# RWKV scan: a tile's decays, keys and receptances are loaded ahead of another tile's output gate

### What does this kernel compute?

```python
def rwkv7_time_mix(x, ...):
    ...                       # r, k, v, decay, a and the output gate g from x
    def step(S, inp):
        r_t, w_t, k_t, v_t, kk_t, b_t = inp
        sa = jnp.einsum('bhij,bhj->bhi', S, -kk_t)
        S = (S * w_t[:, :, None, :] + sa[..., None] * b_t[:, :, None, :]
             + v_t[..., None] * k_t[:, :, None, :])
        y = jnp.einsum('bhij,bhj->bhi', S, r_t)
        return S, y
    _, y = lax.scan(step, S0, xs)
    ...                       # group norm of y over each head
    y = y * gn_g.astype(f32) + gn_b.astype(f32)
    bonus = jnp.sum(r_h * k_h * r_k.astype(f32), axis=-1, keepdims=True) * v_h
    y = (y + bonus.reshape(B, T, C)).astype(x.dtype)
    return (y * g) @ w_o
```

### What does the change do?

SyncE's loop over the tiles issued the gate of tile m - 2 at the end of iteration m, behind the values of tile m and ahead of the decays of tile m + 1. Now iteration m issues the gate of tile m - 3 behind the keys and receptances of tile m and ahead of its values. The gate of tile 5 is then loaded behind the loop, and `load_gate` itself, with its wait on the gated tile before, is as it was.

```diff
                 sp.wait_ge(S["rk_made"], m)
                 sp.dma_start(IN_K, spill[K_][:, m]).then_inc(S["k_loaded"], 16)
                 sp.dma_start(IN_R, spill[R_][:, m]).then_inc(S["r_loaded"], 16)
+                if m >= 3:
+                    load_gate(m - 3)
                 if m >= 2:
                     sp.wait_ge(S["dve_jobs"], OUT["bonus", m - 2][1])
                     sp.wait_ge(S["act_jobs"], OUT["vT", m - 1][1])
                 sp.wait_ge(S["v_spilled"], 64)
                 sp.dma_start(rw("v", m), spill[V_][:, m]).then_inc(S["v_loaded"], 16)
-                if m >= 2:
-                    load_gate(m - 2)
+            load_gate(NT - 3)
             load_gate(NT - 2)
             sp.wait_ge(S["prep_done"], NT)
             load_gate(NT - 1)
```

### What did one profiled run look like?

The page is one execution under the profiler, slowest core; times in us unless marked ns, Lnnn a source line. Parts: engine busy times, 40 slices in busy tenths (PEclk is TensorE's granted clock), DMA queues, the critical chain, the costliest instruction groups (busy, mean ns, idle before and its releaser), DMA issues.

```text
span 2975.7 us, 46831 instructions
## 1 busy us (share of the span) xinstructions
PE 2880.2 (97%) x19488; PEld 2336.2 (79%) x19488; DVE 975.3 (33%) x1447; ACT 946.9 (32%) x1102; POOL 1365.2 (46%) x1111
## 2 busy tenths in 40 slices
PE   8999999999999998899999999999999999999998
PEld 6758778888788886678888788887888877788887
DVE  3441342223312126435553412126211146331213
ACT  3243232222322235642332322224222236422222
POOL 5454444444444453334332444445444457544444
PEclk9999999999999998998889999999999999999999
DMA  5202222222222221441111222222222220222222
GB/s 194 92 15 99 87 97 99 89 95 99 85 100 97 99 99 57 184 167 43 46 46 69 85 92 93 98 99 86 98 99 99 91 97 30 71 85 99 94 90 85
DMA packets 43423, 271.64 MB, mean 91 GB/s; under 512 B 4832, under 2 KB 4960, under 8 KB 13824
## 3 DMA queue, kind: packets, MB, share of 16 engines
q1 hardware_dynamic: 40032, 252.64, 23.6%
q10 hardware_dynamic: 3232, 16.65, 1.4%
HBM read 254.59 MB, written 14.68 MB: 90 GB/s over the span
## 4 chain that ended last, share of the span: by engine, by line
issue 45%; POOL 30%; PE 20%; DVE 2%; DMA 1%; POOLq 1%; DVEq 0%; ACT 0%; SPq 0%
POOL w_lo L558 29%; PE ps L886 4%; PE ps L701 3%; PE ps L702 3%; PE ps L703 3%; PE ps L843 1%; POOL ybuf L633 1%; PE ps L875 1%; PE ps L862 1%; PE ps L798 1%; PE ps L770 1%; DMA scratch<-spill 1%; POOL x_res L669 0%; PE ps L910 0%; PE ps L809 0%
## 5 line engine op out<-in xcount | busy, mean ns | idle before, releaser
L558 POOL TENSOR_TENSOR w_lo<-w_raw,w_hi 128x512 fp32r<-128x512 f32 x876 | 1119.4, 1310 | 1344.9 <-ACT w_hi L1209 1344.9
L701 PE MATMUL ps<-act_hi,w_hi 128*128 128x512 f32 x2240 | 881.1, 393 | 31.4 <-DVE act_lo L1682 17.3
L702 PE MATMUL ps<-act_lo,w_hi 128*128 128x512 f32 x2240 | 875.5, 391 | 0.0
L703 PE MATMUL ps<-act_hi,w_lo 128*128 128x512 f32 x2240 | 875.1, 391 | 0.0
L1209 ACT CAST w_hi<-w_raw 128x2048 fp32r<-128x2048 f32 x219 | 417.9, 1908 | 1014.0 <-PE ps L703 986.8
L701 PEld LDWEIGHTS ps<-act_hi,w_hi 128*128 128x128 f32 x2240 | 422.9, 189 | 135.4 <-issue 35.5
L703 PEld LDWEIGHTS ps<-act_hi,w_lo 128*128 128x128 f32 x2240 | 422.8, 189 | 88.7
L702 PEld LDWEIGHTS ps<-act_lo,w_hi 128*128 128x128 f32 x2240 | 423.0, 189 | 87.7 <-issue 1.2
L701 PE MATMUL ps<-hid_hi,w_hi 128*128 128x512 f32 x1184 | 463.7, 392 | 8.9 <-POOL w_lo L558 8.1
L703 PE MATMUL ps<-hid_hi,w_lo 128*128 128x512 f32 x1184 | 461.4, 390 | 0.0
L702 PE MATMUL ps<-hid_lo,w_hi 128*128 128x512 f32 x1120 | 436.4, 390 | 0.0
(11 more groups left out here) (266 smaller groups left out, 2368.2 us busy)
## 6 DMA issues: line engine op xcount, KB each, us to landing
w_raw<-stream SPq DMA_DIRECT2D x223, 1024.0 KB, 4.8
spill<-work ACTq DMA_DIRECT2D x3, 2048.0 KB, 8.3
scratch<-spill SPq DMA_DIRECT2D x24, 256.0 KB, 4.2
work<-bias_in SPq DMA_DIRECT2D x1, 3072.0 KB, 17.3
work<-spill SPq DMA_DIRECT2D x12, 256.0 KB, 3.4
x_res<-x_in SPq DMA_DIRECT2D x4, 512.0 KB, 7.3
spill<-work ACTq DMA_DIRECT2D x2, 1024.0 KB, 4.9
spill<-area ACTq DMA_DIRECT2D x1, 2048.0 KB, 10.2
```

What stands on the lines that cost most here:

```text
L558: inst = tt(w_lo[:, s, a:a + 512], w_raw[:, s, a:a + 512], w_hi[:, s, a:a + 512].bitcast(F32), ALU.subtract)
L701: mm(out, wh, hi[:, k, :], start=(k == 0) if begin is None else begin, stop=False)
L702: mm(out, wh, lo[:, k, :], start=False, stop=False)
L703: return mm(out, wl, hi[:, k, :], start=False, stop=end)
```

### What were the times without the change?

| | before |
|---|---|
| time, median of three runs | 2976.8 us |
| profiled execution, its own time | 2977.47 us |
| its span | 2975.7 us |
| TensorE (PE) busy | 2880.2 us, 97% |
| GpSimd (POOL) busy | 1365.2 us, 46% |
| VectorE (DVE) busy | 975.3 us, 33% |
| ScalarE (ACT) busy | 946.9 us, 32% |
| chain that ended last | issue 45%, POOL 30%, PE 20%, DVE 2% |

### What was predicted before the run?

The prediction took TensorE and GpSimd's weight splits to bound the whole span, with the change acting only in the scan. Four TensorE mask waits, 4 x 1.65 = 6.6 us, gave 2976.8 - 6.6 = 2970.2; predicted 2970.0 us, range 2964.5 to 2975.0.

### What happened to the run time?

About level: a run takes 0.4% less time than it did.

The kernel after the change takes 2963.1 us (median of 16 runs, 2954.96 to 2972.08), against 2976.18 us for the kernel before (16 runs, 2967.91 to 2981.16). The ratio is 0.996 with a 95% interval of 0.9951 to 0.9969: 13.1 us faster.

What follows compares the result with a forecast made beforehand.

Steps and rivals of the forecast that it cites:

- direction: Whole kernel: faster by over 0.2% at chance 0.53, within 0.2% at 0.44, slower by over 0.2% at 0.03.
- mechanism of the loads: SyncE's queue in the scan: decays requested some 20 us before use, gate not delaying values, all four late loads vanish.
- The step that failed is the sum: TensorE's four waits for the mask behind VectorE's scan: 4 x 1.65 = 6.6 us gained, about 3 to 13.8 us.
- ScalarE's wait for keys: In the scan, ScalarE's 31.6 us of waits over four rounds lie mostly beside the path.
- The upper bound of the forecast: VectorE's waits for late loads over four rounds of the scan, 13.8 us, as the most the change could gain.

### Why the prediction missed the size

The direction and the mechanism of the loads were right. The forecast said that SyncE held the next tile's decays, keys and receptances behind a gate load that waited for GpSimd, and that the new order would request them as soon as the tile before was done with their buffers. The trace after shows it: the decays go out 0.36 us behind the values of the tile before, the scan of VectorE starts without its 2.83 us of idle time, and the 13.8 us of VectorE and 31.6 us of ScalarE that were spent on four late loads are gone. The gate does not delay the values: it goes out 6.5 us ahead of them.

The step that failed is the sum. It took four waits of TensorE for a mask, 4 x 1.65 = 6.6 us, as the whole gain, and so took TensorE's work as fixed: it had no term for the clock. **The main cause of the measured 13.1 us is that the loads no longer come late, and they had cost TensorE two things: waiting, which the forecast priced, and its clock, which it did not.** In one round of the kernel before, TensorE was 0.30 to 0.48 busy from 1468 to 1471 us; then its granted clock fell from 2.4 to 1.2 GHz and stayed there to 1478 us, and a fall like it stood behind each of the four late masks. Over the five rounds from 1377.5 us the clock was 0.87 before and 0.98 after. Of the 20.2 us by which these rounds became shorter in the traces, 16.2 us are busy time of the same matmuls (151.3 us before, 135.1 us after) and 4.0 us are idle time (11.9 to 7.9 us).

That the clock costs time, and does not only go along with the waits, is shown by eight matmuls that nobody reads, put into the stall in each of the five rounds of the kernel before. Every load was as late as before (13.6 and 32.4 us of waits), the clock stayed at 1.00 in four rounds of five, and the five rounds took 159.0 us in place of 163.2 us, with 10.2 us more work in them. The whole kernel took 2968.4 us, 7 us less than the 2975.0 us of the kernel before beside it, but in the traces 5.1 us of the difference lie ahead of the rounds, where neither has such matmuls.

The size of the clock's share is an estimate. The 16.2 us are not it: with the clock kept up and the loads late, the same matmuls were busy for 14.0 us less, and only 4.2 us came back, since a TensorE at full clock reaches the late results sooner and stands there. With the extra matmuls in both kernels the change shortened the five rounds by 9.4 us in place of 20.2, and the kernel by 5.0 in place of 13.1 us. But in the kernel after they are in the way (the five rounds took 149.7 us with them, 143.0 us without), so the difference is an upper bound. By the traces, then, the clock is worth 4.2 to 10.9 of the 20.2 us. The single executions give a share in the middle. The sixteen of the kernel after spread from 2955 to 2972 us in step with their mean clock (0.986 at 2956.7 us, 0.979 at 2970.9 us), for the same instructions. A straight line through them gives 2969.1 us at a clock of 0.980, which is the mean of 29 executions of the kernel before; these took 2974.7 us in the mean. So of the 11.6 us between the two means some 5.5 us remain at the same clock, near the 6.6 us of the forecast, and some 6 us go with the clock. That is a correlation over whole executions and no separate test.

The two levels of the clock are in the Trainium skill, "TensorE: Matmul & The Clock Gate", section "What's actually happening": a gate lets either half or all of the clock pulses through, by how busy the array has been of late. The trace agrees on the two levels: windows of 1 us show 0.50 and 1.00, and values between only beside a change from one to the other. The same page, section "HAM oscillation — how this bites in real kernels", describes a kernel that goes back to the low clock in each iteration because each waits for a DMA. The trace agrees in part: here the clock fell behind each of four late loads, though TensorE was never seen to wait for the late mask longer than 1.9 us at a time, and it also fell twice with no late load ahead.

The forecast also put ScalarE's wait for keys "mostly beside the path". It is on it in part. With the decays alone early the kernel took 2967.8 us, and TensorE then waited for ScalarE's scaled keys (1.2 us in three waits) with a clock of 0.93; with a, keys and receptances alone early it took 2970.9 us at 0.95, with 3.2 us of waits for the mask. Only both together gave 2963.1 us and 0.98.

The upper bound of the forecast, 13.8 us of VectorE's waits, is near the measured 13.1 us by chance. TensorE's idle time fell by only 4.0 us.

What stays open is why the clock still falls in some rounds of the kernel after (0.94 in two of five), and what decides it. In that kernel two windows of 1 us with TensorE 0.11 and 0.30 busy were followed by the full clock, and a single one at 0.30 came 4 us ahead of a fall. Open, too, is how exactly the 13.1 us divide. The change also took away GpSimd's waits for the late loads and for ScalarE's work on them (47.6 us between 1377 and 1560 us before, 16.9 us after). GpSimd then stood as long as before ahead of its gating step (12.6 to 15.6 us a round in both), which speaks against a large part of the gain there, but no run tests it alone.

### What carries over to other kernels?

Where a wait leaves TensorE only partly busy, read the granted clock of the microseconds behind it before taking the wait as the whole price. The busy time of the same matmuls at both levels gives an upper bound of what the clock costs, and not a term to add as it stands: here 14.0 us of busy time came back as 4.2 us. In a queue that serves several consumers in program order, put a load whose wait ends late behind those whose buffers come free early, and move every load of a stage, since the next one in line takes over as the stall. If a stall can't be removed, a few matmuls that nobody reads, in a free bank and as long as the wait, are a cheap trial of whether the clock matters. Read it by stage, in the trace, since such matmuls can be in the way, and the two kernels can differ ahead of them as well.

### What was not expected of the hardware?

- The clock fell behind short waits: TensorE was 0.30, 0.48 and 0.42 busy in three windows of 1 us, with 1.22 us as its longest idle time, and then ran at 1.2 GHz for about 7 us while it was nearly fully busy. A spread pair of matmuls took 2.07 us there and 1.09 to 1.12 us at the full clock.
- A fall of clock hides waits. With the clock held up, the kernel before showed 0.61 us of waiting for ScalarE's keys that had no row of its own before, and TensorE's idle time, with the extra matmuls counted as idle, went from 11.9 to 21.7 us over the five rounds.
- Both kernels with extra matmuls in the rounds came to the rounds about 5 us sooner than the same kernels without them (1328.08 against 1333.16 us, 1329.07 against 1334.25 us), and between 100 and 200 us their clock was 0.97, where the four traces without extra matmuls show 0.93 to 0.95. Whether the extra matmuls bring that about is not shown. In the kernel after it went with equal medians (2963.4 us with them, 2963.1 us without), although the five rounds had become 6.7 us longer.
